# One step of VectorE's expert loop moved across the loop's edge, and a joint root with shared scaling at the end

## The edit

VectorE's loop body now begins with the second half of the gathered rows and with the low parts of groups 4 to 7 of the same item, which it did at the end of the body before, for the item that follows, and ahead of the loop for the first item. The first item's gather uses the banks of all others, and ScalarE no longer waits for ilo before it empties psY. At the end GpSimd makes both inverse roots in one go. VectorE multiplies the first half of each row block by the gain and ScalarE scales it by the root; VectorE does both to the second half. A set of TensorE products into psB, whose results nobody reads, is gone.

```diff
         def half_of_bank(half):
-            return psY[:, 2 * half:2 * half + 2, :]
+            return psY[:, 2 - 2 * half:4 - 2 * half, :]
...
-        def slot_bank(i, q):
-            return psY[:, q, :] if i is None else psY[:, 2 + q, :]
+        def slot_bank(q):
+            return psY[:, 2 + q, :]
...
             for tb in range(TB):
+                sp.wait_ge(out_first, tb + 1)
                 sp.wait_ge(out_rows, tb + 1)
                 sp.dma_start(out[0, tb * P:(tb + 1) * P, :], out_row(tb)).then_inc(stored, 16)
...
             for q in range(2):
-                gather_hi(None, q)
+                gather_hi(0, q)
             n = n_items(act)
             with act.Fori(0, n) as i:
                 item_split(i, AHEAD, AHEAD + 2)
                 act.wait_ge(gate_set, i + 1)
                 act.wait_ge(y_stored, 16 * (i + 1))
-                act.wait_ge(ilo_done, KD * (i + 1))
...
+            act.wait_ge(rstd_done, 1)
+            for tb in range(TB):
+                act.wait_ge(out_gained, tb + 1)
+                part = out_row(tb)[:, 0:W]
+                nc.scalar.activation(part, part, ACT.Copy, scale=rstd[:, 1, tb:tb + 1]).then_inc(out_first, 1)
...
-            for tb in range(TB):
-                at = rstd[:, 1, tb:tb + 1]
-                pool.wait_ge(ssq_done, PARTS.index((0, tb)) + 1)
-                link(nc.gpsimd.tensor_scalar(at, ssq[:, 0, tb:tb + 1], EPS, None, ALU.add))
-                pool.wait_ge(ssq_done, PARTS.index((1, tb)) + 1)
-                link(nc.gpsimd.tensor_tensor(at, at, ssq[:, 1, tb:tb + 1], ALU.add))
-                nc.gpsimd.tensor_tensor(at, at, halfneg[:, 0:1], ALU.pow).then_inc(rstd_done, 1)
+            at = rstd[:, 1, :]
+            pool.wait_ge(ssq_done, 2)
+            link(nc.gpsimd.tensor_scalar(at, ssq[:, 0, :], EPS, None, ALU.add))
+            pool.wait_ge(ssq_done, 4)
+            link(tt(at, at, ssq[:, 1, :], ALU.add))
+            tt(at, at, halfneg[:, 0:TB], ALU.pow).then_inc(rstd_done, 1)
...
             for q in range(2):
                 add_block(psA[:, q, :], q, block_added, 2)
-            item_halve(0, AHEAD // 2, AHEAD - 2, 2)
             dve.wait_ge(block_done, 2)
...
-            gather_lo(None, 0)
-            item_halve(0, AHEAD - 2, AHEAD, 2)
-            gather_lo(None, 1)
+            gather_lo(0, 0)
             n = n_items(dve)
             with dve.Fori(0, n) as i:
+                gather_lo(i, 1)
+                item_halve(i, AHEAD // 2, AHEAD, 2)
                 done = AHEAD
...
                 gather_lo(i + 1, 0)
                 item_halve(i, stop, IG)
                 item_halve(i + 1, 0, AHEAD // 2)
-                gather_lo(i + 1, 1)
-                item_halve(i + 1, AHEAD // 2, AHEAD, 2)
...
             dve.wait_ge(gain_in, 16)
+            dve.wait_ge(add_done, 2 * TB)
             for tb in range(TB):
-                dve.wait_ge(rstd_done, tb + 1)
-                nc.vector.scalar_tensor_tensor(out=out_row(tb), in0=rowbuf[:, tb, :], scalar=rstd[:, 1, tb:tb + 1],
-                                               in1=gain, op0=ALU.mult, op1=ALU.mult).then_inc(out_rows, 1)
+                dve.wait_ge(ssq_done, tb + 1)
+                nc.vector.tensor_tensor(out_row(tb)[:, 0:W], rowbuf[:, tb, 0:W], gain[:, 0:W], ALU.mult).then_inc(out_gained, 1)
+            dve.wait_ge(rstd_done, 1)
+            for tb in range(TB):
+                nc.vector.scalar_tensor_tensor(out=out_row(tb)[:, W:D], in0=rowbuf[:, tb, W:D], scalar=rstd[:, 1, tb:tb + 1],
+                                               in1=gain[:, W:D], op0=ALU.mult, op1=ALU.mult).then_inc(out_rows, 1)
...
-            pe.wait_ge(ilo_done, KD * n + KD)
+            pe.wait_ge(ihi_done, 2 * n + 2)
+            pe.wait_ge(ilo_done, KD * n + KD // 2)
...
-            pe.wait_ge(lo_done, used_at(n, AHEAD))
-            still = ihi[:, :, :].rearrange("p k t -> p (k t)")
-            moving = whi[:, :, :].rearrange("p g n -> p (g n)")
-            for s_at, m_at in ((0, 0), (0, 8), (0, 4), (8, 0), (8, 8), (0, 2)):
-                for _ in range(3):
-                    mm(psB[:, 0, :], still[:, s_at:s_at + P], moving[:, m_at:m_at + W], start=True, stop=True)
-            for s_at, m_at in ((0, 0), (0, 8), (0, 4), (0, 12), (8, 8)):
-                for _ in range(5):
-                    mm(psB[:, 1, 0:T], moving[:, s_at:s_at + P], still[:, m_at:m_at + T], start=True, stop=True)
```

More of the change, by code:

```diff
@@ L359, in trunk @@
         m_hlo = sem("m_hlo")
+        out_gained = sem("out_gained")
+        out_first = sem("out_first")
         out_rows = sem("out_rows")
@@ L738, in gather_hi @@
             def gather_hi(i, q):
-                act.wait_ge(gather_mm, q + 1 if i is None else 2 * i + (q + 1))
+                act.wait_ge(gather_mm, 2 * i + (q + 1))
                 for a in range(4):
                     col = GAIN_ROW[3] + 4 * q + a
-                    ins = nc.scalar.activation(ihi[:, 4 * q + a, :], slot_bank(i, q)[:, a * P:(a + 1) * P], ACT.Copy,
+                    ins = nc.scalar.activation(ihi[:, 4 * q + a, :], slot_bank(q)[:, a * P:(a + 1) * P], ACT.Copy,
                                                scale=gain_cols[:, col:col + 1])
@@ L1349, in gather_lo @@
             def gather_lo(i, q):
-                dve.wait_ge(ihi_done, q + 1 if i is None else 2 * i + (q + 1))
+                dve.wait_ge(ihi_done, 2 * i + (q + 1))
                 for a in range(4):
@@ L1353, in gather_lo @@
                     nc.vector.scalar_tensor_tensor(
-                        out=ilo[:, k, :], in0=slot_bank(i, q)[:, a * P:(a + 1) * P], scalar=gain_cols[:, col:col + 1],
+                        out=ilo[:, k, :], in0=slot_bank(q)[:, a * P:(a + 1) * P], scalar=gain_cols[:, col:col + 1],
                         in1=f(ihi[:, k, :]), op0=ALU.mult, op1=ALU.subtract).then_inc(ilo_done, 1)
@@ L1662, in turn_rows @@
                 for k in range(4 * half, 4 * half + 4):
-                    ins = nc.tensor.transpose(psY[:, 2 * half + tb, k % 4 * P:(k % 4 + 1) * P],
+                    ins = nc.tensor.transpose(half_of_bank(half)[:, tb, k % 4 * P:(k % 4 + 1) * P],
                                               resT[:, k, tb * P:(tb + 1) * P], ident[:, :])
@@ L1710, in gather_part @@
                     for k in range(4 * q, 4 * q + 4):
-                        ins = mm(psY[:, q, (k % 4) * P:(k % 4 + 1) * P],
+                        ins = mm(slot_bank(q)[:, (k % 4) * P:(k % 4 + 1) * P],
                                  rows_[:, tb * D + k * P:tb * D + (k + 1) * P], pick[:, tb, :],
@@ L1720, in turn_slots @@
                 for k in range(4 * q, 4 * q + 4):
-                    ins = nc.tensor.transpose(psY[:, 2 + q, (k % 4) * P:(k % 4 + 1) * P], slot_rows[:, k * P:(k + 1) * P],
+                    ins = nc.tensor.transpose(slot_bank(q)[:, (k % 4) * P:(k % 4 + 1) * P], slot_rows[:, k * P:(k + 1) * P],
                                               ident[:, :])
```

## The program it belongs to

```python
def rms_norm(x, g, eps=NORM_EPS):
    x32 = x.astype(jnp.float32)
    y = x32 * lax.rsqrt(jnp.mean(x32 * x32, axis=-1, keepdims=True) + eps)
    return (y * g.astype(jnp.float32)).astype(x.dtype)

def swiglu(u, w_gate, w_up, w_down):
    return (jax.nn.silu(u @ w_gate) * (u @ w_up)) @ w_down

def moe_swiglu(h, router, w_gate, w_up, w_down):
    ...
    top_v, top_i = lax.top_k(logits, TOP_K_EXPERTS)
    w = jax.nn.softmax(top_v, axis=-1)
    gates = jnp.sum(jax.nn.one_hot(top_i, N_EXPERTS, dtype=jnp.float32) * w[..., None], axis=1)
    out = jnp.zeros_like(tok)
    for e in range(N_EXPERTS):
        out = out + gates[:, e:e + 1].astype(tok.dtype) * swiglu(tok, w_gate[e], w_up[e], w_down[e])
    ...

def reference(...):
    h = x
    for i in range(DEPTH):
        ...
        h = h + mix
        ...
        h = h + ffn
    return rms_norm(h, final_norm)
```

## Where the time went without the edit

| | before |
|---|---|
| median of 3 runs | 1453.02 us |
| profiled execution: time / span | 1454.59 / 1452.5 us |
| TensorE busy | 1436.3 us (99%) |
| VectorE busy | 1142.8 us (79%) |
| ScalarE busy | 998.0 us (69%) |
| GpSimd busy | 119.3 us (8%) |
| DMA queues' mean rate | 303 GB/s |
| longest waits of TensorE in the expert stage | 3.0 us (scatter, on ylo), 13.9 us in 48 pieces (weight loads, on wlo) |

### Profiler output for the unedited kernel

The page is one execution under the profiler, slowest core; times in us unless marked ns, Lnnn a source line. Parts: engine busy times, 40 slices in busy tenths (PEclk is TensorE's granted clock), DMA queues, the critical chain, the costliest instruction groups (busy, mean ns, idle before and its releaser), DMA issues.

```text
span 1452.5 us, 22714 instructions
## 1 busy us (share of the span) xinstructions
PE 1436.3 (99%) x7906; PEld 1215.6 (84%) x7906; DVE 1142.8 (79%) x1065; ACT 998.0 (69%) x1316; POOL 119.3 (8%) x142
## 2 busy tenths in 40 slices
PE   9999999999999999999999999999999999999998
PEld 8888999999898778877877877787787777778777
DVE  6776555566657888888888888898888898888887
ACT  5565544446558777777877777787787777778775
POOL 1000000000005410100100100010010010004100
PEclk9999999999999999999999999999999999999999
DMA  9833453474426999999999999999999999999991
GB/s 334 329 125 116 175 185 138 167 251 162 159 97 227 367 385 390 378 383 364 354 388 360 352 388 372 355 374 375 369 349 392 369 352 381 371 366 346 360 389 44
DMA packets 191733, 440.80 MB, mean 303 GB/s; under 512 B 5249, under 2 KB 23874, under 8 KB 191682
## 3 DMA queue, kind: packets, MB, share of 16 engines
q1 hardware_dynamic: 188400, 429.05, 80.6%
q0 software_dynamic: 2544, 8.42, 2.2%
q10 hardware_dynamic: 738, 2.64, 0.5%
HBM read 430.63 MB, written 9.46 MB: 303 GB/s over the span
## 4 chain that ended last, share of the span: by engine, by line
PE 92%; DVE 4%; ACT 3%; issue 1%; POOL 0%; DVEq 0%; ACTq 0%; POOLq 0%
PE psA L1414 10%; PE psA L1416 10%; PE psA L1415 10%; PE psB L1416 10%; PE psB L1414 10%; PE psB L1415 10%; PE psY L1414 9%; PE psY L1416 8%; PE psY L1415 8%; PE psB L1728 2%; DVE wlo L1011 1%; ACT whi L556 1%; PE psY L1562 1%; PE psY L1531 1%; PE psY L1546 1%
## 5 line engine op out<-in xcount | busy, mean ns | idle before, releaser
L1268 DVE TENSOR_TENSOR wlo<-ring,whi 128x2048 fp32r<-128x2048 f32 (+1 forms) x364 | 763.2, 2135 | 122.5 <-ACT whi L736 122.5
L736 ACT CAST whi<-ring 128x1024 fp32r<-128x1024 f32 x676 | 676.6, 1056 | 94.7 <-PE psY L1416 58.6
L1011 DVE TENSOR_TENSOR wlo<-ring,whi 128x1024 fp32r<-128x1024 f32 (+2 forms) x104 | 152.9, 1488 | 56.8 <-ACT whi L556 56.4
L1414 PE MATMUL psY<-whi,hhi 128*128 128x512 f32 x448 | 183.6, 410 | 0.0
L1414 PE MATMUL psB<-whi,ihi 128*128 128x512 f32 x448 | 180.6, 403 | 0.0
L1416 PE MATMUL psB<-whi,ilo 128*128 128x512 f32 x448 | 177.8, 397 | 0.0
L1414 PE MATMUL psA<-whi,ihi 128*128 128x512 f32 x448 | 177.4, 396 | 0.3 <-DVE ilo L1353 0.3
L1416 PE MATMUL psA<-whi,ilo 128*128 128x512 f32 x448 | 177.1, 395 | 0.0
L1416 PE MATMUL psY<-whi,hlo 128*128 128x512 f32 x448 | 177.1, 395 | 0.0
L1415 PE MATMUL psY<-wlo,hhi 128*128 128x512 f32 x448 | 176.7, 394 | 0.0
L1415 PE MATMUL psA<-wlo,ihi 128*128 128x512 f32 x448 | 176.5, 394 | 0.0
(11 more groups left out here) (304 smaller groups left out, 2263.5 us busy)
## 6 DMA issues: line engine op xcount, KB each, us to landing
ring<-in_moe_w_gate SPq DMA_DIRECT2D x57, 2048.0 KB, 9.1
ring<-in_moe_w_up SPq DMA_DIRECT2D x56, 2048.0 KB, 9.4
ring<-in_moe_w_down SPq DMA_DIRECT2D x56, 2048.0 KB, 9.8
ring<-in_ffn_w_gate SPq DMA_DIRECT2D x5, 2048.0 KB, 8.9
ring<-in_ffn_w_up SPq DMA_DIRECT2D x5, 2048.0 KB, 8.2
ring<-in_ffn_w_down SPq DMA_DIRECT2D x5, 2048.0 KB, 7.7
ring<-in_moba_w_qkv SPq DMA_DIRECT2D x8, 1024.0 KB, 7.5
ring<-in_diff_w_qkv SPq DMA_DIRECT2D x6, 1024.0 KB, 13.6
```

The source lines that it names most:

```text
L736: nc.scalar.copy(hi_of(NG + m, 2), item_part(ring, j, g, 2)).then_inc(hi_done, 2)
L1011: nc.vector.tensor_tensor(part_of(wlo, s, g, size), part_of(ring, s, g, size), f(hi_of(m, size)), ALU.subtract).then_inc(lo_done, size)
L1268: nc.vector.tensor_tensor(item_part(wlo, j, g, step), item_part(ring, j, g, step), f(hi_of(NG + m, step)), ALU.subtract).then_inc(lo_done, ...
L1414: mm(ps, xh, wh, start=start, stop=False, skip_group_check=shared)
```

## On the chip

Run time stayed within half a per cent, down by 0.2%.

The kernel after takes 1451.13 us, the median of 20 runs (1450.19 to 1451.65); the kernel before, run beside it, 1454.26 us (20 runs, 1452.6 to 1455.39). The ratio is 0.998, interval 0.9974 to 0.9986. The profiled execution took 1451.32 us with a span of 1449.5 us, against 1454.59 and 1452.5 before.

What follows compares the result with a forecast made beforehand. TensorE was taken to bound the expert loop, with the gain in the tail: 3.1 + 1.1 - 0.5 - 0.1 = 3.6 us saved, predicting 1449.4 us, range 1448.1 to 1451.2.

Steps and rivals of the forecast that it cites:

- the scatter starts 2.4 us earlier: Tail: without gather and differences for an item that never runs, VectorE's first ylo ends at 1438.15 rather than 1440.5.
- TensorE's clock stays high: Scatter: with under 1 us idle the granted clock stays near 1.0, not 0.55; last add near 1441.9 instead of 1444.96.
- nothing per pass of the loop: Loop's edge: VectorE's moved gather and differences cost nothing per pass, as TensorE reaches group 4 with 1.6 us of slack.
- The rival: Loop's edge: VectorE's branch back costs 0.6 us beyond the slack at eight edges, 4.8 us, about 1454.2; no separate chance.
- 0.4 us lost in the first pass: First pass: groups 4 and 5, split after the second gathered half, are ready about 462.5 us against a need near 462.1.
- 0.3 us regained in the router's block: Ahead of the third block's add: a 1.22 us VectorE difference goes, bringing back about 0.3 of the 0.4 us lost.
- root and scaling 1.1 us shorter: Last add to last scaled row: squares 0.8, joint root 1.2, two half-row scalings 1.4, 3.4 us instead of 4.5.
- the closer stores give back 0.5 us: End: the two stores, 0.7 us apart instead of 2, overlap and give back about 0.5 us.
- the unread products hid behind the last store: End: the removed TensorE products had run hidden behind the last store; no gain was counted for them.
- The smaller doubt: Tail: the gain vector lands 3.8 us after its issue at 1437.75, just before VectorE now wants it.

## Afterwards

### Why the prediction had the direction and the mechanism, and took the gain too large

The main cause of the gain: VectorE no longer works, ahead of ylo, the low part of the last item's result, for an item that never runs. Before, 3.47 us of such work (1.12 us gather, 2.35 us differences) stood in front of the products that scatter the last item, and TensorE idled 2.99 us. A kernel with the loop's part of the change and the old end gained 3.0 us (ratio 0.9981, 0.9972 to 0.999), as the whole change does (3.1 us, ratio 0.998). With only that work put back into the changed kernel the wait was 2.98 us again and the time no different from before (ratio 0.9998, 0.9988 to 1.0007; its median was 1.25 us lower, but the executions of both kernels fall into a shorter and a longer group in different shares, and in neither group was it faster than before).

- Forecast: the scatter starts 2.4 us earlier. Right: 2.39 us, counted from the last expert product.
- Forecast: with under 1 us of idle time TensorE's clock stays high, worth 0.7 us up to the last add. Right in kind: 0.59 us idle, granted clock 1.00 instead of 0.55 over the scatter, products 0.23 instead of 0.43 us apart, and VectorE's adds 0.60 us apart set the pace. It brought 0.96 us, of which the forecast had 0.7. With unread products filling the old wait, and no earlier start, the trace showed 0.95 us of it; the time alone didn't separate it (ratio 0.9998, 0.9989 to 1.0007). The two paces belong to the chip's two levels, 1.2 and 2.4 GHz. The Trainium skill, "TensorE: Matmul & The Clock Gate", section "Wait — 56ns, not 53.3ns?", puts products of 512 columns 426.7 ns apart at the lower one; the 0.43 us of before agrees.
- Forecast: nothing per pass of the loop, thanks to 1.6 us of slack. Right: the offset to before is 0.44, 0.45 and 0.43 us at three edges in a row, and 0.45 us over all eight items. The rival, a branch that costs more than the slack at each of eight edges, falls.
- Forecast: 0.4 us lost in the first pass, 0.3 us regained in the router's block. The first half held (0.46 us), the second failed: the step that went wrong is the one that took VectorE for the limit there. VectorE was indeed freed of a 1.22 us difference, but then sat 0.87 us waiting for TensorE's product. The third add came 0.12 us earlier and the item's first product not at all (459.27 against 459.26).
- Forecast: root and scaling 1.1 us shorter. They were 0.82 shorter; the term that was mis-sized is the joint root, taken as 1.2 us and measured as 1.43 (end of the squares 1442.88 to end of the root 1444.31). Its add took 0.49 us instead of 0.19: it started beside VectorE's new gain products (1442.16 to 1443.45) and ended just behind them, and the root of two columns took 0.72 us instead of 0.58.
- Forecast: the closer stores give back 0.5 us. They gave back 0.71, from 3.03 to 3.74 us behind the last row. The joint root and the shared scaling alone, in the kernel before, therefore brought nothing that can be measured (ratio 0.9997, 0.9988 to 1.0006): 0.82 us gained, 0.73 given back.
- Forecast: the unread products hid behind the last store. Right: put back into the changed kernel they left it at 1451.16 us, against 1451.13.
- The smaller doubt was that the gain vector lands too late for VectorE. It did not come true, by some 0.3 us: it landed near 1441.8 us, and VectorE finished its last add at 1442.07.

The steps that failed are thus sizes of terms: the time regained in the router's block 0.3 us too large, root and scaling 0.3, stores 0.2, set against 0.25 too little for the clock; 3.0 us by the traces for a forecast of 3.6. Of these only the first is a wrong step and not only a wrong size. The absolute time missed by more, 1451.13 for 1449.4, because it was counted from a median of three runs, 1453.02 us, where twenty runs of the same kernel gave 1454.26. So of the 1.7 us by which the forecast was too low, 1.2 are the starting level and 0.5 the gain. The measured median lies at the upper end of the forecast range (1448.1 to 1451.2), and 0.998 of 1454.26, 1451.35 us, just above it.

That the kernel before has two groups of executions 1.6 us apart was not allowed for, neither in the level nor in the gain. The sum was made from a trace of the longer group. Against the shorter group the change is worth about 1.6 us, about half of the 3.2 us against the longer one. If the shorter executions kept the higher clock through the old wait, which no trace shows, the 0.96 us for the clock is not to be had there.

### What to carry to other kernels

In a loop that prepares the next pass, put as little of that work as the slack allows ahead of the branch back: what stands there runs once more after the last pass, and on a busy engine it delays whatever follows the loop. Ask also what a shorter wait does to TensorE's clock, since here, in traces of the longer executions, a wait cut from 3.0 to 0.6 us gave another 0.96 us. If two small steps are joined so that two stores leave together, count the end from the last store's landing: here 0.82 us gained ahead of the stores gave 0.71 us back behind the last row.

### What the runs showed of the hardware

- GpSimd's add of one column took 0.19 us alone and 1.03 to 1.04 us when it started during VectorE's 1.28 us scaling of a row, in before and in the kernel with the loop's part alone. In the latter it started at 1442.91, with VectorE at work from 1442.61 to 1443.89, and ended 0.06 us behind it. In the joint form the add took 0.49 and 0.53 us, again ending 0.05 to 0.06 us behind VectorE's product. Each of these adds was done only when VectorE was, as if it waited for VectorE's instruction to end; no run tested that by itself. GpSimd's addition of a constant that started together with VectorE's scaling (1446.18 us, before) was not held up and took 0.22 us. The Trainium skill, "SBUF — State Buffer", section "Who interferes with whom", says that a VectorE instruction with two SBUF inputs contends with a GpSimd instruction that reads SBUF; the adds agree.
- A TensorE wait of 2.96 to 2.99 us was followed by the lower clock through nearly all of the scatter in three traces (0.55 in two of them by the view of stretches), and waits of 0.59 and 0.61 us by 1.00 or by products 0.23 us apart. In the trace of before the clock fell inside the wait, ahead of the scatter's first product. Eleven of 33 executions of the kernel before may have kept the higher level, by their mean clock; no trace of one shows it.
- The two output stores of 512 KB had a median of 2.6 us from issue to landing when issued 2.0 us apart, and 3.0 us when issued about 0.65 us apart.
